# Half of a projection split behind the convolution units, two output projections interleaved, in a hybrid S5 and short-convolution layer on eight cores

## Chip and metric

One Trainium2 chip, all 8 cores, one launch. Each core computes 128 of the 1024 positions of the sequence. The time is device microseconds of the slowest core, lower is better.

## What is computed

The reference, cut to what matters here (D = 1024, S = 512, 1024 positions, float32):

```
h = rms_norm(x) ; proj = h @ w_in
u_ssm | g_ssm | xc | bc | cc | g_conv | r_ssm | r_conv = split(proj)
y  = s5_ssm(u_ssm)                      # 32 groups x 16 channels, 64 complex states each
y  = gelu(y);  y = y * sigmoid(y @ w_glu + b_glu);  y = y * silu(g_ssm)
yA = y @ w_ssm_out
z  = bc * causal_dwconv3(cc * xc) * silu(g_conv)
yB = z @ w_conv_out
merged = sigmoid(r_ssm) * yA + sigmoid(r_conv) * yB
x  = x + rms_norm(merged @ w_o)
x  = x + rms_norm((p @ w_ple) * sigmoid(x @ w_ple_gate))
```

## The kernel before

All weights stream through SBUF once per core, in "units" of 128 x 1024 floats (512 KB). `UNITS` is their order, and SP issues their DMAs in that order into a ring of 14 buffers (`raw`, RAW = 14). SP waits before each until the unit 14 earlier has left its buffer. The PE, VectorE (DVE) and ScalarE (ACT) programs are lists written out by hand, each running in order, with semaphores between them.

There are three ways to multiply a unit. **Channel units** (`channel_unit`, L1340: gc, gs, bc, xc, cc, glu) and **native rows** (`native_rows`, L1352: the second half of rc and both halves of rs) use float32 matmuls straight from `raw`; the profile has two records for each such matmul. **Split units** (`natural_unit`, `three`, L1312 to L1314: the first half of rc, and all of co, so, wo, ple and gate) use three fp32r matmuls for each product: hi x hi, hi x lo, lo x hi. For those, ACT writes the high part of the unit (`hi_upto`, L514) and DVE subtracts it from `raw` (`lo_piece`, L750) for the low part. Both walk one list, `PIECES`, in its order. PE waits for the low part with `wait_lo`, and SP may refill the `raw` buffer when the low part is done. The parts of tail units lie in a ring of 9 pairs.

The names: rc and rs are the columns of `w_in` for the two merge gates (`sig_rc`, `sig_rs`), co is W_conv_out, so is W_ssm_out, wo is W_o. A unit ("rs", 1, kk) holds rows 256 kk to 256 kk + 255 of the second 512 columns. `hx` is the normed input, `hx_hi` and `hx_lo` its two parts.

DVE runs the state space part: `states(c)` for four channel tiles (L1067 to L1098: products from PSUM, a scan at L1085, products back), each 128x1024 and 128x512 operations in a chain. `y_in` and `y_out` make the GELU around an ACT sigmoid (`gelu`). For the convolution, `conv_product(pair)` multiplies cc and xc, ACT's `last_tap` starts the sum, `conv_taps` adds the other two taps and multiplies by `sg`, ACT's `conv_hi` writes the high part and `conv_lo` the low part; `cv_ready` then releases co units. `gate_product(half)` multiplies bc into `sg`. `y2` is the GLU product on DVE after ACT's sigmoid of the glu bank (L679), and `y2_hi` and `y2_lo` its parts; `y2_ready` releases so units.

PE before: gc, the transposes and the earlier blocks' states, gs, the inputs of the scan, rc, rs, with `first_outputs` after unit ("rs", 1, 2), bc, the xc and cc pairs with `outputs(2)` and `outputs(3)` between, glu, then co and so of half 0, co and so of half 1 with the first `merged_transposes` inside, wo, ple, six small matmuls on `ones` (`keep_clock`, IN_WAIT), the transposes of `x1`, and gate. After wo, ACT squares the two banks, and DVE makes the norm:

```
dve.wait_ge(rows_loaded, 48)       # post_row, x_own and ple_row, 16 each
normed_product(0) ... residual(part)
```

Of the kernel before, what the change touches and what calls it, by code (L numbers as in the profile page):

```python
# [35 lines left out]
def unit_list():  # L36
# [4 lines left out]
    for name in ("rc", "rs"):  # L41
        units += natural(name, 0, D) + natural(name, 1, D)
# [3 lines left out]
    units += channels("glu", KS // 2)  # L46
    for half in range(2):
        units += natural("co", half, D) + natural("so", half, SSM_W)
# [12 lines left out]
EARLY_SPLIT = natural("rc", 0, D)  # L61

# [15 lines left out]
def build_block(nc, first_in, x_slabs, x_blocks, x_rows, x_ext, x_nat, p_t, w_units, b_blk, b_pack, c_pack, post_norm,  # L78
# [13 lines left out]
    WARM_UP, IN_WAIT = 18, 6  # L92
# [6 lines left out]
    BANKS += [(("rs", 0), (2,)), (("y", 0), (3,)), (("bu", 1), (4, 5, 6, 7)), (("rs", 1), (0,)), (("bc", 0), (1,))]  # L99
    BANKS += [(("bc", 1), (2,)), (("xc", 0), (0,)), (("cc", 0), (4,)), (("xc", 1), (5,)), (("cc", 1), (6,))]  # L100
    BANKS += [(("xc", 2), (7,)), (("cc", 2), (0,)), (("xc", 3), (1,)), (("cc", 3), (2,)), (("glu", 0), (3,))]
# [22 lines left out]
    PIECES += [(u, None) for u in EARLY_SPLIT]  # L124
# [6 lines left out]
    with ctx:  # L131
# [9 lines left out]
        HI_KB = [56, 64, 72, 80, 164, 88, 96, 160, 108]  # L141
        LO_KB = [60, 68, 76, 84, 168, 92, 100, 104, 112]
# [3 lines left out]
        hx_hi = at("hx_hi", 80, [P, KD, NT], f32r)  # L146
        hx_lo = at("hx_lo", 84, [P, KD, NT], f32r)
        early_hi = ring_hi[0:3] + [at("early_hi", 168, [P, 1024], f32r)]
        early_lo = ring_lo[0:3] + [at("early_lo", 172, [P, 1024], f32r)]
        wu_hi = at("wu_hi", 88, [P, KD, SSM_W], f32r)  # L150
# [124 lines left out]
        rows_loaded = sem("rows_loaded")  # L275
# [69 lines left out]
        def hi_lo(u):  # L345

            if u[0] == "wu":
                cols = slice(2 * u[1], 2 * u[1] + 2)
                return flat(wu_hi[:, cols, :]), flat(wu_lo[:, cols, :])
            if u in EARLY_SPLIT:  # L350
                return early_hi[u[2]][:], early_lo[u[2]][:]
            return ring_hi[ring_slot(u)][:], ring_lo[ring_slot(u)][:]
# [54 lines left out]
        def _(sp):  # L407
# [7 lines left out]
            for u in UNITS:  # L415
# [12 lines left out]
                if u == ("ple", 0, 0):  # L428

                    sp.wait_ge(state_ready, KS)  # L430
                    sp.dma_start(post_row[:], post_norm.partition_broadcast(P)).then_inc(rows_loaded, 16)
                if u == ("gate", 0, 2):
                    sp.dma_start(ple_row[:], ple_norm.partition_broadcast(P)).then_inc(rows_loaded, 16)
                if u == ("ple", 1, 0):
                    sp.dma_start(x_own[:], x_nat).then_inc(rows_loaded, 16)
# [5 lines left out]
                if n >= RAW:  # L441

                    before = UNITS[n - RAW]
                    if before[0] in SPLIT or before in EARLY_SPLIT:
                        wait_lo(sp, before)
                    else:
                        wait_used(sp, before)
# [33 lines left out]
        def _(act):  # L481
# [186 lines left out]
            hi_tail("co", 0, 3)
            conv_hi(2)
            xc_copy(3)  # L670
            hi_tail("co", 1, 0)
            last_tap(3)
            hi_tail("co", 1, 1)
            conv_hi(3)
            hi_tail("co", 1, 2)
# [5 lines left out]
            last.then_inc(glu_sig, 1)  # L681
            act.wait_ge(y2_done, 1)
# [31 lines left out]
        def _(dve):  # L714
# [352 lines left out]
            def states(c):  # L1067
# [18 lines left out]
                                     x.rearrange("p r i t -> p (r i t)"), 0.0, ALU.mult, ALU.add).then_inc(scan_done, 1)  # L1086
                dve.wait_ge(scan_done, c + 1)
# [52 lines left out]
            dve.wait_ge(hx_hi_done, 1)  # L1140
            V.tensor_tensor(hx_lo[:], hx[:, :, HALO:TX], hx_hi[:].bitcast(f32), ALU.subtract).then_inc(hx_split, 1)
# [4 lines left out]
            combine("a1", slice(0, 6, 2), slice(1, 6, 2))  # L1146
            combine("a2", slice(0, 7, 4), slice(2, 7, 4))
# [8 lines left out]
            states(2)  # L1156
# [5 lines left out]
            gate_product(0)  # L1162
            y_out(2)
            y_in(3)
            y_out(3)
            gate_product(1)
            dve.wait_ge(y1_ready, KS)
            dve.wait_ge(sgs_ready, 1)
# [18 lines left out]
            conv_lo(2)
            lo_tail("so", 0, 1)
            conv_product(3)
            lo_tail("co", 1, 0)  # L1190
            conv_taps(3)
            lo_tail("co", 1, 1)
            conv_lo(3)
            lo_tail("co", 1, 2)
# [35 lines left out]
            lo_tail("co", 1, 3)  # L1230
            merge_conv(0)
            lo_tail("so", 1, 1)
            merge_ssm(0)
# [8 lines left out]
            dve.wait_ge(rows_loaded, 48)  # L1242
# [26 lines left out]
            run(inverse_rms_column(rstd_o[:], ssq_o[:, 0:1], ssq_o[:, 1:2]), second_product())  # L1269
            for part in range(len(X_PARTS)):  # L1270
# [6 lines left out]
            lo_tail("gate", 1, 3)  # L1277
            for part, cols in enumerate(PARTS):
# [18 lines left out]
        def _(pe):  # L1297
# [199 lines left out]
            native_rows("rs", (0, 1), {(1, 2): first_outputs})  # L1497
            channel_units("bc", 0, KD, {2: lambda: outputs(1)})
            for pair in range(KD // 2):
                for name in ("xc", "cc"):  # L1500
                    for i in range(2):
                        channel_unit((name, 2 * pair + i), own_and_halo, KD, TX)
                    if (name, pair) == ("xc", 0):
                        outputs(2)
                    if (name, pair) == ("xc", 1):
                        outputs(3)
            pe.wait_ge(y1_ready, KS)
# [6 lines left out]
            for half in range(2):  # L1514
                o = opened(("co", half))
                for kk in range(KD // 2):
                    pe.wait_ge(cv_ready, kk + 1)
                    natural_unit(("co", half, kk), o, cv_hi, cv_lo, KD)
                    if half == 1 and kk == 2:
                        merged_transposes(0)  # L1520
                pe.wait_ge(y2_ready, 1)
                o = opened(("so", half))
                for kk in range(KS // 2):
# [135 lines left out]
```

## Time and profile before

| | |
|---|---|
| median of 3 runs | 219.07 us (218.09 to 243.01) |
| profiled execution | 218.55 us; the slowest core's span is 216.8 us (core 2) |
| spans of the eight cores | 215.4, 215.6, 216.8, 216.6, 215.6, 215.6, 215.0, 215.1 us |
| busy, core 2 | PE 96%, DVE 86%, ACT 46%, POOL 1% |
| DMA | 58.6 MB, mean 270 GB/s |
| mean granted TensorE clock | 0.988 to 0.994 |

Rows are of core 2, the slowest, unless a group names another. Times inside a trace count from the start of the core's span. The profiled execution's own time lies 1.75 us above the slowest span. The 243.01 was a disturbed run.

### The profile page before, as it was taken

The page shows a single profiled execution, that of the slowest core. Times are in us where ns is not written, and L with a number is a line of the kernel's source. Part 1 is how long each engine was busy: PE and PEld are TensorE (multiplying, and loading weights), DVE is VectorE, ACT ScalarE, POOL GpSimd, SP SyncE. Part 2 cuts the span into 40 slices and gives each one's busy share as a digit, 9 for nine tenths or more (in the row PEclk, how much of TensorE's full clock was granted, in tenths as well). Part 3 has the DMA queues.
Part 4 walks back from the last instruction along what each step waited for, and adds up shares of the span by engine and source line. Part 5 has one row for each costly group of instructions (what it writes and reads, how often), then busy time and mean ns, then how long its engine had stood idle before and what let it go on. Part 6 is the DMA issues. An engine that isn't in the chain of part 4 may idle for free.

```text
span 216.8 us, 3774 instructions; the slowest of 8 cores (215.0 to 216.8 us)
## 1 busy us (share of the span) xinstructions
PE 207.1 (96%) x1434; PEld 176.5 (81%) x1434; DVE 187.2 (86%) x392; ACT 99.6 (46%) x162; POOL 1.9 (1%) x9
## 2 busy tenths in 40 slices
PE   8999999999999999999999999999999999999950
PEld 8988888888999999744469999999997888886850
DVE  0787989999997699999999999786998999979953
ACT  3485778401859811052130100136667764758440
POOL 1000000100000000000000000000000000000000
PEclk9999999999999999999999999999999999999995
DMA  6999999999999389999988989899899999994002
GB/s 184 289 268 407 303 305 327 356 336 353 339 308 287 125 242 262 291 296 339 302 283 236 276 248 302 262 286 276 304 263 330 313 265 316 317 341 184 0 0 97
DMA packets 16866, 58.63 MB, mean 270 GB/s; under 512 B 1872, under 2 KB 2256, under 8 KB 16848
## 3 DMA queue, kind: packets, MB, share of 16 engines
q1 hardware_dynamic: 16704, 58.13, 85.1%
q8 instruction: 11, 0.18, 0.4%
q10 hardware_dynamic: 144, 0.26, 0.4%
q14 instruction: 7, 0.06, 0.1%
HBM read 57.86 MB, written 0.52 MB: 269 GB/s over the span
## 4 chain that ended last, share of the span: by engine, by line
PE 67%; DVE 17%; DMA 9%; ACT 3%; issue 2%; DVEq 0%; ACTq 0%; POOL 0%; SPq 0%; POOLq 0%
PE banks L1340 22%; PE banks L1352 10%; DMA ple_row<-in_ple_norm 9%; DVE ring_lo L750 8%; PE banks L1312 5%; PE banks L1314 5%; PE banks L1313 5%; PE banks L1379 3%; PE banks L1382 3%; PE banks L1385 3%; PE banks L1309 3%; PE banks L1427 3%; DVE cv L756 2%; PE banks L1411 2%; PE banks L1450 1%
## 5 line engine op out<-in xcount | busy, mean ns | idle before, releaser
L1340 PEld LDWEIGHTS banks<-hx,raw 128*128 128x128 f32 x576 | 65.1, 191 | 1.3 <-issue 1.1
L1340 PE MATMUL banks<-hx,raw 128*128 128x128 f32 (+1 forms) x576 | 65.9, 275 | 0.0
L750 DVE TENSOR_TENSOR ring_lo<-raw,ring_hi 128x1024 fp32r<-128x1024 f32 (+1 forms) x44 | 48.9, 1135 | 5.8 <-ACT ring_hi L514 5.5
L514 ACT ACTIVATE ring_hi<-raw 128x1024 fp32r<-128x1024 f32 (+1 forms) x44 | 41.7, 983 | 4.0 <-DMA raw<-in_w_units 2.8
L1352 PE MATMUL banks<-raw,hx 128*128 128x512 f32 x48 | 21.0, 594 | 0.0
L1352 PEld LDWEIGHTS banks<-raw,hx 128*128 128x128 f32 x48 | 9.0, 190 | 10.7 <-issue 10.5
L562 ACT ACTIVATE decay<-small 128x1016 f32<-128x1016 f32 x4 | 4.2, 1049 | 25.0 <-DVE rot L1085 15.0
L1312 PE MATMUL banks<-wu_hi,ring_hi 128*128 128x512 f32 x32 | 12.6, 392 | 0.0
L1314 PE MATMUL banks<-wu_hi,ring_lo 128*128 128x512 f32 x32 | 12.5, 390 | 0.0
L1313 PE MATMUL banks<-wu_lo,ring_hi 128*128 128x512 f32 x32 | 12.5, 389 | 0.0
L533 ACT ACTIVATE u_prior<-banks,rstd_u 128x512 f32<-128x512 f32 x7 | 4.3, 692 | 13.0 <-DVEq L960 13.0
L523 ACT ACTIVATE rows_x<-rows_x 128x1024 f32<-128x1024 f32 x8 | 8.4, 1060 | 3.1 <-DMA rows_x<-in_x_rows 3.0
L1309 PE MATMUL banks<-ones 128*128 128x128 f32 x48 | 8.7, 362 | 1.0 <-POOL ones L469 1.0
L1309 PEld LDWEIGHTS banks<-ones 128*128 128x128 f32 x48 | 8.5, 274 | 1.1 <-POOL ones L469 1.0
L1085 DVE TENSOR_TENSOR_SCAN rot<-decay,rot 128x1024 f32<-128x1024 f32 x4 | 9.2, 2292 | 0.1
L1379 PE MATMUL banks<-wu_hi,ring_hi 128*128 128x512 f32 x32 | 8.7, 392 | 0.0
L1382 PE MATMUL banks<-wu_hi,ring_lo 128*128 128x512 f32 x32 | 8.6, 389 | 0.0
L1385 PE MATMUL banks<-wu_lo,ring_hi 128*128 128x512 f32 x32 | 8.6, 389 | 0.0
L756 DVE SCALAR_TENSOR_TENSOR wu_lo<-raw,first_tile,wu_hi 128x512 fp32r<-128x512 f32 x8 | 6.0, 747 | 2.9 <-ACT wu_hi L498 2.9
L1312 PE MATMUL banks<-ring_hi,xt_hi 128*128 128x256 f32 (+1 forms) x24 | 8.1, 337 | 0.3 <-DVE ring_lo L750 0.2
L498 ACT ACTIVATE wu_hi<-raw,first_tile 128x512 fp32r<-128x512 f32 x8 | 5.7, 716 | 4.6 <-DMA raw<-in_w_units 4.6
L1313 PE MATMUL banks<-ring_lo,xt_hi 128*128 128x256 f32 (+1 forms) x24 | 7.6, 319 | 0.0
(199 smaller groups left out, 376.6 us busy)
## 6 DMA issues: line engine op xcount, KB each, us to landing
raw<-in_w_units SPq DMA_DIRECT2D x87, 512.0 KB, 6.7
rows_x<-in_x_rows SPq DMA_DIRECT2D x8, 512.0 KB, 13.0
raw<-in_x_blocks SPq DMA_DIRECT2D x4, 512.0 KB, 10.3
raw<-in_x_slabs SPq DMA_DIRECT2D x3, 512.0 KB, 9.1
hx<-in_x_ext SPq DMA_DIRECT2D x1, 520.0 KB, 13.0
b_c<-in_b_blk SPq DMA_DIRECT2D x1, 512.0 KB, 6.3
post_row<-in_post_norm SPq DMA_DIRECT2D x1, 512.0 KB, 15.2
x_own<-in_x_nat SPq DMA_DIRECT2D x1, 512.0 KB, 17.4
```

What stands on the lines that cost most here:

```text
L514: S.activation(hi[:, cols], raw_piece(piece), ACT.Copy).then_inc(hi_done, 1)
L750: return V.tensor_tensor(o, a, b, op)
L756: return V.scalar_tensor_tensor(out=o, in0=a, scalar=s, in1=b, op0=op0, op1=op1)
L1309: M.matmul(o[:, 0:P], ones[:], ones[:], start=True, stop=True)
L1312: M.matmul(o, s_hi, m_hi, start=first, stop=False)
L1313: M.matmul(o, s_hi, m_lo, start=False, stop=False)
L1314: return M.matmul(o, s_lo, m_hi, start=False, stop=last)
L1340: last = M.matmul(o[:, cols], w[:, at_k:at_k + P], moving(k), start=(k == 0), stop=(k == k_count - 1))
L1352: last = M.matmul(o, own(k), slot(u)[:, half_cols(j)], start=(k == 0), stop=(k == KD - 1))
L1379: M.matmul(o[b], x_hi[:, b, :], wu_hi[:, k, :], start=(k == 0), stop=False)
L1382: M.matmul(o[b], x_lo[:, b, :], wu_hi[:, k, :], start=False, stop=False)
L1385: last = M.matmul(o[b], x_hi[:, b, :], wu_lo[:, k, :], start=False, stop=(k == KD - 1))
```

## The change

- The four units ("rs", 1, kk) move in `UNITS` and on PE from before bc to behind the last cc pair, and become split units (`LATE_SPLIT`): ACT and DVE make their parts in buffers of their own (`late_hi`, `late_lo`), between the convolution steps.
- `first_outputs` runs after bc unit 1, and `outputs(1)` to `outputs(3)` move by some units. `gate_product(0)` and `(1)` move from behind `states(3)` to before and into `states(2)`.
- On PE and in `UNITS` the order becomes co half 0 (4 units), co half 1 units 0 and 1, so half 0, co half 1 units 2 and 3, so half 1 unit 0, the first merged transposes, so half 1 unit 1.
- On DVE, y2 comes right behind `conv_lo(3)`, with five splits fewer ahead of it.
- `hx_hi` and `hx_lo` get other places in SBUF, and are made later: `hx_hi` on ACT behind the early splits, `hx_lo` on DVE behind the first `combine`.
- `rows_loaded` becomes three semaphores: `post_loaded` ahead of the norm's first product, `own_loaded` ahead of the residual, `ple_row_loaded` ahead of the last stage. `ple_row` is loaded after all units. IN_WAIT goes from 6 to 2.

The diff, cut to its core:

```diff
+    units += natural("rc", 0, D) + natural("rc", 1, D) + natural("rs", 0, D)
...
+    units += natural("rs", 1, D) + channels("glu", KS // 2)
+    units += natural("co", 0, D) + natural("co", 1, D)[:2] + natural("so", 0, SSM_W)
+    units += natural("co", 1, D)[2:] + natural("so", 1, SSM_W)
...
+LATE_SPLIT = natural("rs", 1, D)
...
-    WARM_UP, IN_WAIT = 18, 6
+    WARM_UP, IN_WAIT = 18, 2
...
-                if u == ("gate", 0, 2):
-                    sp.dma_start(ple_row[:], ple_norm.partition_broadcast(P)).then_inc(rows_loaded, 16)
...
+            sp.dma_start(ple_row[:], ple_norm.partition_broadcast(P)).then_inc(ple_row_loaded, 16)
...
# ACT, behind decay_of(3)
             xc_copy(0)
+            gelu(1)
+            xc_copy(1)
+            hi_tail("rs", 1, 0)
             gelu(2)
+            last_tap(0)
+            last_tap(1)
+            hi_tail("rs", 1, 1)
+            conv_hi(0)
+            xc_copy(2)
+            hi_tail("rs", 1, 2)
+            conv_hi(1)
+            last_tap(2)
+            hi_tail("rs", 1, 3)
             gelu(3)
             hi_tail("co", 0, 0)
             conv_hi(2)
             xc_copy(3)
+            hi_tail("co", 0, 2)
+            last_tap(3)
+            hi_tail("co", 0, 3)
+            conv_hi(3)
             hi_tail("co", 1, 0)
+            sigmoid_gate("rs", 1)
             hi_tail("co", 1, 1)
...
# DVE
-            dve.wait_ge(hx_hi_done, 1)
-            V.tensor_tensor(hx_lo[:], hx[:, :, HALO:TX], hx_hi[:].bitcast(f32), ALU.subtract).then_inc(hx_split, 1)
             c_blocks()
...
             combine("a1", slice(0, 6, 2), slice(1, 6, 2))
+            dve.wait_ge(hx_hi_done, 1)
+            V.tensor_tensor(hx_lo[:], hx[:, :, HALO:TX], hx_hi[:].bitcast(f32), ALU.subtract).then_inc(hx_split, 1)
...
             y_in(0)
-            states(2)
+            gate_product(0)
+            states(2, lambda: gate_product(1))
...
             conv_product(0)
+            lo_tail("rs", 1, 0)
+            conv_product(1)
             conv_taps(0)
+            lo_tail("rs", 1, 1)
             conv_lo(0)
             conv_taps(1)
+            lo_tail("rs", 1, 2)
+            conv_lo(1)
+            conv_product(2)
+            lo_tail("rs", 1, 3)
+            y_in(3)
+            conv_taps(2)
+            y_out(3)
             lo_tail("co", 0, 0)
+            link(tt(sgs[:], y1[:], sgs[:], ALU.mult))
+            conv_lo(2)
             lo_tail("co", 0, 1)
+            conv_product(3)
             lo_tail("co", 0, 2)
+            conv_taps(3)
             lo_tail("co", 0, 3)
             conv_lo(3)
             dve.wait_ge(glu_sig, 1)
             V.tensor_tensor(y2[:], glu_gate[:], sgs[:], ALU.mult).then_inc(y2_done, 1)
+            lo_tail("co", 1, 0)
             dve.wait_ge(y2_hi_done, 1)
             V.tensor_tensor(y2_lo[:], y2[:], y2_hi[:].bitcast(f32), ALU.subtract).then_inc(y2_ready, 1)
...
+            lo_tail("so", 0, 1)
+            merge_conv(0)
+            lo_tail("co", 1, 3)
+            merge_ssm(0)
+            lo_tail("so", 1, 1)
...
-            dve.wait_ge(rows_loaded, 48)
+            dve.wait_ge(post_loaded, 16)
```

## Rows read from the trace of the kernel before

**Rows 1.** Windows, core 2: stretch, length, busy of each engine, clock, DMA share, GB/s

```profile
168.00:180.00 12.00, 12.00 (x56) 9.90 (x55) 11.79 (x13) 8.25 (x10) 0.00 (x0) 1.00 0.98 287
```

**Rows 2.** Timeline of PE, core 2: start, length, operation, idle before it

```profile
84.86 0.50 PE L1312 MATMUL banks<-ring_hi,hx_hi 128*128 128x512 f32 x1
...
90.43 7.03 PE L1352 MATMUL banks<-raw,hx 128*128 128x512 f32 x16
...
109.40 0.43 PE L1450 MATMUL banks<-s_r,c_cols 128*32 128x128 f32 x8
...
111.08 1.98 PE L1352 MATMUL banks<-raw,hx 128*128 128x512 f32 x4
112.90 5.52 PE L1340 MATMUL banks<-hx,raw 128*128 128x128 f32 x48
...
158.15 3.73 PE L1340 MATMUL banks<-y,raw 128*128 128x128 f32 x32
...
182.18 0.48 PE L1312 MATMUL banks<-ring_hi,m_hi 128*128 128x512 f32 x1
...
190.45 0.39 PE L1312 MATMUL banks<-ring_hi,pt_hi 128*128 128x512 f32 x1
```

**Rows 3.** Timeline of DVE, core 2, around the early splits

```profile
64.09 1.23 DVE L1141 TENSOR_TENSOR hx_lo<-hx,hx_hi 128x1024 fp32r<-128x1024 f32 x1
...
69.88 1.23 DVE L750 TENSOR_TENSOR ring_lo<-raw,ring_hi 128x1024 fp32r<-128x1024 f32 x1 [1.31 <-ACT ring_hi L514]
```

**Rows 4.** Timeline of DVE, core 2, the last two states and behind them

```profile
125.54 0.35 DVE L1128 SCALAR_TENSOR_TENSOR y<-u_f,first_tile,banks 128x128 f32<-128x128 f32 x1
...
126.66 1.22 DVE L750 TENSOR_TENSOR rot<-banks,turn_r 128x1024 f32<-128x1024 f32 x1
...
136.80 0.29 DVE L1138 TENSOR_TENSOR y<-y,gelu_part 128x128 f32<-128x128 f32 x1
...
137.92 0.68 DVE L1004 TENSOR_TENSOR sg<-banks,sg 128x512 f32<-128x512 f32 x1
```

**Rows 5.** Timeline of DVE, core 2, the convolution and y2

```profile
140.28 0.35 DVE L1128 SCALAR_TENSOR_TENSOR y<-u_f,first_tile,banks 128x128 f32<-128x128 f32 x1 [1.48 <-PE banks L1450]
...
143.81 1.26 DVE L756 SCALAR_TENSOR_TENSOR cv<-xcs,first_tile,cv 128x128 f32<-128x128 f32 x4 [0.33 <-ACT cv L596]
...
149.92 1.23 DVE L750 TENSOR_TENSOR ring_lo<-raw,ring_hi 128x1024 fp32r<-128x1024 f32 x1 [1.43 <-ACT ring_hi L514]
151.06 0.42 DVE L1172 TENSOR_TENSOR cv_lo<-cv,cv_hi 128x256 fp32r<-128x256 f32 x1
...
165.47 0.68 DVE L1196 TENSOR_TENSOR y<-glu_gate,sgs 128x512 f32<-128x512 f32 x1
166.85 0.69 DVE L1198 TENSOR_TENSOR y_lo<-y,y_hi 128x512 fp32r<-128x512 f32 x1 [0.70 <-ACT y_hi L683]
```

**Rows 6.** Timeline of DVE, core 2, from the merge to the end

```profile
183.09 0.69 DVE L1219 TENSOR_TENSOR m_lo<-banks,m_hi 128x512 fp32r<-128x512 f32 x1
...
191.73 0.69 DVE L1248 SCALAR_TENSOR_TENSOR og<-banks,post_row 128x512 f32<-128x512 f32 x1 [1.38 <-DMA ple_row<-in_ple_norm]
...
194.33 1.54 DVE L1254 SCALAR_TENSOR_TENSOR x<-og,rstd_o,x_own 128x256 f32<-128x256 f32 x3
...
212.05 1.54 DVE L1293 SCALAR_TENSOR_TENSOR e_val<-e_gain,rstd_e,x 128x512 f32<-128x512 f32 x3
```

**Rows 7.** Timeline of ACT, core 2: a last tap, a high part, the GLU sigmoid

```profile
142.98 0.69 ACT L596 ACTIVATE cv<-xcs,first_tile 128x128 f32<-128x128 f32 x2 [1.35 <-DVE xcs L1106]
...
148.84 1.04 ACT L514 ACTIVATE ring_hi<-raw 128x1024 fp32r<-128x1024 f32 x1
...
164.19 1.12 ACT L679 ACTIVATE glu_gate<-banks,first_tile 128x128 f32<-128x128 f32 x4
```

**Rows 8.** Timeline of DVE, core 3, the same stage as rows 6

```profile
193.56 1.54 DVE L1254 SCALAR_TENSOR_TENSOR x<-og,rstd_o,x_own 128x256 f32<-128x256 f32 x3
...
211.86 1.54 DVE L1293 SCALAR_TENSOR_TENSOR e_val<-e_gain,rstd_e,x 128x512 f32<-128x512 f32 x3
```

More of the change, by code:

```diff
@@ L123, in build_block @@
     PIECES += [(u, None) for u in UNITS if u[0] == "x"]
-    PIECES += [(u, None) for u in EARLY_SPLIT]
+    PIECES += [(u, None) for u in EARLY_SPLIT + LATE_SPLIT]
     PIECES += [(u, None) for u in UNITS if u[0] in TAIL]
@@ L505, in hi_upto @@
                         wait_side(act, ("e_t", G // 4 - 1))
+                    elif u in LATE_SPLIT:
+                        if u[2] == 0:
+                            wait_used(act, EARLY_SPLIT[-1])
+                        elif u[2] == 3:
+                            wait_side(act, ("out", KS - 1))
+                        else:
+                            act.wait_ge(state_ready, KS)
                     else:
@@ L513, in hi_upto @@
                                 wait_side(act, ("out", KS - 1))
+                            if n == RING:
+                                wait_used(act, LATE_SPLIT[0])
+                            if n >= TAIL_RING - 2:
+                                wait_used(act, LATE_SPLIT[-1])
                     S.activation(hi[:, cols], raw_piece(piece), ACT.Copy).then_inc(hi_done, 1)
@@ L636, in _ @@
                     hi_upto((EARLY_SPLIT[b // 2], None))
+            act.wait_ge(hx_ready, 1)
+            S.activation(hx_hi[:], hx[:, :, HALO:TX], ACT.Copy).then_inc(hx_hi_done, 1)
             silu_gc(1)
@@ L681, in _ @@
             last.then_inc(glu_sig, 1)
+            hi_tail("so", 0, 0)
             act.wait_ge(y2_done, 1)
@@ L1065, in c_blocks, with states @@
                         ins.then_inc(c_ready, 1)
-            def states(c):
+            def states(c, between=None):
                 q = slice(4 * c, 4 * c + 4)
@@ L1086, in states @@
                                      x.rearrange("p r i t -> p (r i t)"), 0.0, ALU.mult, ALU.add).then_inc(scan_done, 1)
+                if between:
+                    between()
                 dve.wait_ge(scan_done, c + 1)
@@ L1502, in _ @@
                         channel_unit((name, 2 * pair + i), own_and_halo, KD, TX)
-                    if (name, pair) == ("xc", 0):
+                    if (name, pair) == ("xc", 1):
                         outputs(2)
-                    if (name, pair) == ("xc", 1):
+                    if (name, pair) == ("xc", 2):
                         outputs(3)
+            o = opened(("rs", 1))
+            for u in LATE_SPLIT:
+                natural_unit(u, o, hx_hi, hx_lo, KD)
             pe.wait_ge(y1_ready, KS)
@@ L1512, in merged_transposes, with conv_out, ssm_out @@
                 transposes(("m_t", half), lambda i: sig_rc[:, 4 * half + i, :])
-            for half in range(2):
-                o = opened(("co", half))
-                for kk in range(KD // 2):
+            def conv_out(half, first, end):
+                o = opened(("co", half)) if first == 0 else ps(("co", half))
+                for kk in range(first, end):
                     pe.wait_ge(cv_ready, kk + 1)
                     natural_unit(("co", half, kk), o, cv_hi, cv_lo, KD)
-                    if half == 1 and kk == 2:
-                        merged_transposes(0)
+            def ssm_out(half, first, end):
                 pe.wait_ge(y2_ready, 1)
-                o = opened(("so", half))
-                for kk in range(KS // 2):
+                o = opened(("so", half)) if first == 0 else ps(("so", half))
+                for kk in range(first, end):
                     natural_unit(("so", half, kk), o, y2_hi, y2_lo, KS)
+            conv_out(0, 0, 4)
+            conv_out(1, 0, 2)
+            ssm_out(0, 0, 2)
+            conv_out(1, 2, 4)
+            ssm_out(1, 0, 1)
+            merged_transposes(0)
+            ssm_out(1, 1, 2)
             o_half = [opened(("wo", half)) for half in range(2)]
```

81 lines of the change are left out of this document (24 added, 57 removed).

## The prediction

> **What bounds the kernel now.** I read the page's busy shares first, then PE's timeline (does it pause?), then DVE's and ACT's beside it (how far ahead of PE are they?), then the same on other cores. PE runs on with hardly a pause from 84.86 to 190.45: what is taken off PE there would move the end, if the others keep up [rows 2]. Behind the convolution three resources are near full at once: in the 12 us from 168 PE is busy 12.00, DVE 11.79, and the DMA share is 0.98 [rows 1]. So PE's lead over DVE has to be read for each step. DVE ends the low part of the merge's second half at 183.78 (183.09 plus 0.69) [rows 6]. PE takes it for unit ("wo", 0, 2), two units of 1.37 us behind 182.18, at 184.9: DVE is 1.1 us ahead there, no more [rows 2]. Behind wo, everything to the end hangs on the norm's chain on DVE.
>
> **PE: the split saves 1.4 us.** A split half of 24 matmuls takes 5.57 us (84.86 to 90.43), with 0.1 of it start. A native half has 16 records at 0.43 each (rs's last four: 111.08 to 112.90 with its drain), 6.9 us [rows 2]. So 6.9 less 5.5, and 1.4 us is PE's part of the gain.
>
> **DVE: four low parts more.** One costs 1.14 us from start to start (149.92 to 151.06) [rows 5]: 4.56 us. ACT pays four times 0.95 to 1.04 [rows 7] and has room. The question of this change is whether DVE finds 4.56 us in its holes.
>
> **DVE: hx_lo later costs 1.14 us.** It ran at 64.09, ahead of c_blocks, and DVE then waited 1.31 us for ACT at 69.88 [rows 3]. Gone from there, it makes that wait 1.15 longer, since ACT's pace there is set by PE's blocks and not by hx_hi. Behind the first combine there is no hole: the combine, the first state and all four states run back to back. So 1.14 us lands on the chain to the states. PE needs hx_split at 84.86 and gets it about 84.75: at most 0.2 us lost [rows 2].
>
> **DVE: the gate products ahead.** Both (0.60 each; busy 0.68 [rows 4]) leave the stage behind states(3) and go into states(2), whose chain has no holes: states(3) ends 1.2 later and the work behind it is 1.2 shorter. PE has them ready: bc starts 6.9 and 1.7 us (outputs 0 and scan inputs, 109.40 to 111.08) earlier, at 104.5, and with those 1.7 put behind two bc units reaches bc's end at about 121. They go to nothing, except that a hole of 1.48 us that DVE had at 140.28 [rows 5] is gone as well, since PE's outputs(3) is then done early. A state takes 10.14 us (126.66 to 136.80), y_in with y_out 1.12 (125.54 to 126.66) [rows 4]. states(3) ends at 136.8 + 1.14 + 1.2 = 139.1.
>
> **PE's new order, if nothing stalls it.** bc and the pairs took 45.25 us (112.90 to 158.15), and hold 1.7 us more now: they end at 104.5 + 45.25 + 1.7, or 151.5. The late half ends at 157.0, glu (3.5) at 160.6, co half 0 at 166.1 [rows 2]. The late low parts and y1 are ready before, as the walk below shows.
>
> **DVE's walk from 139.1**, with 0.20 for y_out, 0.92 for y_in, 0.34 for a conv product or conv_lo, 1.65 for the taps with the product by sg (143.81 to 145.46), 1.14 for a low part, 0.60 for sgs [rows 4, 5]:
> - y_out, y_in(2), a wait of 0.4 for the sigmoid, y_out: 140.85. Product 0, low part, product 1, taps 0: 144.3.
> - Low part (0.25 wait), conv_lo, taps 1: 147.65. Low part, conv_lo, product 2: 149.45.
> - The fourth late low part waits for ACT, whose list puts last_tap(2) ahead of its high part, and that waits for product 2. Product, 0.6 for the two taps, 1.04 for the high part [rows 7]: a wait of 1.8. The nearest row is the 1.43 at 149.92, where conv_hi stands in the same place [rows 5]. Done at 152.4, needed by PE at 155.6.
> - y_in(3), taps 2, y_out, low part, sgs, conv_lo, low part, product 3, low part, taps 3, low part, conv_lo: 163.0. Taps 3 end at 161.6.
> - y2 waits for the glu sigmoid. ACT has, behind taps 3: conv_hi 0.3, a high part 0.95, rs's sigmoid 0.5, a high part 0.95, the four glu sigmoids 1.12 [rows 7], so 165.5. DVE idles 2.6 us. Taking y2 ahead of the splits gives nothing: y2 starts at 165.6, where it started at 165.47 [rows 5], and only five splits (co half 0, and the first of half 1 behind y2) stand where nine did.
> - y2_lo then starts at 167.4, 0.55 later than the 166.85 of before, with a low part between [rows 5].
>
> **Behind y2.** Before, 4 splits fewer were left at this point. Now DVE has 0.55 + 4.56 more, less some 0.45 of short waits that a late DVE no longer meets (an estimate; the one before y2_lo alone was 0.70, and is 0 with a low part in it) [rows 5]. Its second merged_lo starts at 183.09 + 4.65, some 187.7, and ends at 188.4 [rows 6]. PE meanwhile stops several times, for 0.3 to 1.4 us: at the fifth co unit (166.1, its low part comes at 167.5), at so half 1, at wo's first unit (181.2 for 179.1), at the second merged transposes. wo's last four units take 5.45 us from 188.6, so wo ends at 194.1 against 190.45: +3.65 [rows 2, 6]. The saved 1.4 us of PE are gone into these stops, and the 1.1 us of lead too.
>
> **The norm and the end.** The wait of 1.38 us for ple_row goes [rows 6]. Some 0.3 of it DVE would have waited anyway for ACT's squares, an estimate, so 1.1 us is gained: x1 started 3.88 us behind wo's end, and starts 2.8 behind it, at 196.9. post_row and x_own are issued about 170, and what is queued before them is the same. ple_row goes last. If the DMA moves the same bytes without a hole, it lands near 198, and it is first read at about 208. On core 3, 0.2 us behind, that wait was not there: x1 starts at 193.56 [rows 8]. But its stretch from x1 to the last product is 18.30 us where core 2's is 17.72 (212.05 less 194.33) [rows 6, 8]. Six matmuls of IN_WAIT cover that stretch's start, and with two PE is free when x1 comes: I take 17.72 for both. The last product starts on core 2 at 214.6, on core 3 at about 193.56 + 3.65 + 17.72, or 214.9. The slowest was 212.05: +2.85.
>
> **Sum.** 218.55 + 2.85 = 221.4 us. The median of the runs, 219.07, lies 0.5 above that execution, and the fastest 0.5 below, so I leave it at that. Bounds of what no row shows: DVE's waits (5.0 in the walk; the rows of before show 3.9 in that stretch, so 4 to 6) give 1 us to either side. The 1.1 us of ple_row counts fully on core 2 and not on core 3: 1 us to either side again. Together 219.4 to 223.4.
>
> **Rivals.**
> - *DVE keeps up.* If the wait for y2 fell away (2.6 us: the glu sigmoid comes from PE's 160.6 and not from ACT's list) and that of 1.8 as well, DVE would be level with before within 0.3, and PE would gain its share: between 218.55 - 1.4 - 1.1 = 216.0 and 218.4. For it speaks that four waits of before in this stage sum to 3.9 us, nearly the 4.56 added [rows 5]. Against it that both waits come out of the order of the lists, each DVE to ACT to DVE. 0.12.
> - *TensorE's clock falls.* PE now stops five times between 166 and 186. Before, the granted clock stood at 1.00 through 168 to 180 [rows 1], with PE never stopped for long. Should the stops bring it to its lower level, 1.2 instead of 2.4 GHz, from the merge to the transposes, wo and ple take 13.6 us where they took 8.2, of which some 5 are on the path: 226.5, slower by 3.4%. It decides only if the clock of 180 to 195 is well under 1.00. The Trainium skill has such a rule (TensorE: Matmul & The Clock Gate, "A second HAM failure mode: psum-queue depth-cycling"): TensorE idling briefly between groups of matmuls made the clock swing between both levels. By that rule this rival would come first. The trace speaks against: the stops are 1.4 us at most, with busy stretches between. 0.05.
> - *The late waits cost twice.* The gate weights: SP refills a buffer when a tail unit's low part is done, so late low parts make late issues, and with the DMA at 0.98 a hole in it can't be made up. The last gate unit is issued at 184 where the last was at 180.5. If it landed over 20 us later, the last splits would wait 1.4 us: 222.8. Inside the range. 0.08.
> - *The change doesn't act.* ACT or SP might hold back the late units so that PE waits at 151.5 for rs. Their buffers come free with units used before 132, so 0.02.
>
> **Chances.** The forecast case 0.73 and the gate weights 0.08 beside it, DVE keeps up 0.12, the clock 0.05, no action 0.02. A measurement of this kernel tells about 2%, 4.4 us, from no change: below 214.7, above 223.5. Faster 0.03, slower 0.10 (the clock and the upper edge of the forecast), same 0.87. The range leaves out the clock and most of the first rival: 218.5 to 223.6.
>
> **What would show it.** The late half: 24 matmuls in 5.5 us from about 151.5. DVE: a wait of about 1.8 before the fourth late split and of 2.6 before y2, with y2 at 165 to 166. PE stops at the fifth co unit, at so half 1, at wo's start and at the second merged transposes; wo ends 3 to 4 us later. No wait for ple_row. The prediction is wrong if y2 starts before 164, or if the states don't start 1.1 us later.

## The result, and the profile after

The changed kernel takes 220.80 us (median of 6 runs, 220.62 to 221.08); beside it the kernel before took 218.89 us (6 runs). The ratio is 1.0121 [1.0098, 1.0143]: slower by 1.2%, some 2.6 us (the two medians lie 1.9 apart), where 221.4 us was forecast. The ratios leave out executions over 1.5% above the fastest of their kernel, like the 243.01, and the medians have them. The profiled execution took 220.84 us with spans of 217.7 to 219.0 us; the slowest is core 5, and the granted clock of all cores is 0.988 to 0.993.

Busy time on core 5, from the page, and DVE's fullest stretch in the windows, to be held beside [rows 1]:

```profile
PE 205.1 (94%) x1434; PEld 175.7 (80%) x1434; DVE 190.8 (87%) x396; ACT 103.2 (47%) x166; POOL 1.9 (1%) x9
```

```profile
168.00:180.00 12.00, 11.33 (x50) 8.82 (x51) 11.96 (x14) 6.96 (x9) 0.00 (x0) 1.00 1.00 342
```

PE no longer fills this stretch (11.33 of 12.00, where it had 12.00), and DVE does (11.96, from 11.79). By these shares the bound behind y2 has moved from PE to DVE.

DVE's timeline, core 5, the rows that answer to [rows 3 to 6]:

```profile
70.41 1.23 DVE L770 TENSOR_TENSOR ring_lo<-raw,ring_hi 128x1024 fp32r<-128x1024 f32 x1 [1.68 <-ACT ring_hi L531]
...
84.04 1.22 DVE L1168 TENSOR_TENSOR hx_lo<-hx,hx_hi 128x1024 fp32r<-128x1024 f32 x1
...
95.92 1.22 DVE L770 TENSOR_TENSOR rot<-banks,turn_r 128x1024 f32<-128x1024 f32 x1
...
139.51 0.29 DVE L1160 TENSOR_TENSOR y<-y,gelu_part 128x128 f32<-128x128 f32 x1
...
151.74 1.23 DVE L770 TENSOR_TENSOR late_lo<-raw,late_hi 128x1024 fp32r<-128x1024 f32 x1 [1.77 <-ACT late_hi L531]
...
166.06 0.69 DVE L1217 TENSOR_TENSOR y<-glu_gate,sgs 128x512 f32<-128x512 f32 x1 [2.43 <-ACT glu_gate L698]
...
187.95 0.68 DVE L1241 TENSOR_TENSOR m_lo<-banks,m_hi 128x512 fp32r<-128x512 f32 x1
...
194.22 0.68 DVE L1271 SCALAR_TENSOR_TENSOR og<-banks,post_row 128x512 f32<-128x512 f32 x1
...
197.32 1.54 DVE L1277 SCALAR_TENSOR_TENSOR x<-og,rstd_o,x_own 128x256 f32<-128x256 f32 x3
...
215.04 1.54 DVE L1318 SCALAR_TENSOR_TENSOR e_val<-e_gain,rstd_e,x 128x512 f32<-128x512 f32 x3
```

The two waits of the walk are there (1.77 for ACT's fourth late high part, 2.43 for the glu sigmoid), the wait for `ple_row` is gone.

PE's timeline, core 5: the late half, glu, the four stops, the start of ple, beside [rows 2]:

```profile
151.73 0.48 PE L1337 MATMUL banks<-late_hi,hx_hi 128*128 128x512 f32 x1
...
157.29 3.73 PE L1365 MATMUL banks<-y,raw 128*128 128x128 f32 x32
160.77 0.48 PE L1337 MATMUL banks<-ring_hi,cv_hi 128*128 128x512 f32 x1
...
168.03 0.47 PE L1337 MATMUL banks<-ring_hi,cv_hi 128*128 128x512 f32 x1 [1.56 <-DVE ring_lo L770]
...
177.37 0.47 PE L1337 MATMUL banks<-ring_hi,y_hi 128*128 128x512 f32 x1 [0.53 <-DVE ring_lo L770]
...
181.82 0.47 PE L1337 MATMUL banks<-ring_hi,m_hi 128*128 128x512 f32 x1 [1.00 <-DVE m_lo L1241]
...
185.81 0.66 PE L1427 MATMUL banks<-ident,sig_rc 128*128 128x128 f32 x4 [1.01 <-DVE sig_rc L1236]
...
194.51 0.39 PE L1337 MATMUL banks<-ring_hi,pt_hi 128*128 128x512 f32 x1
```

The stops sum to 4.1 us.

**Reading small steps.** In one execution the cores lie up to 1.6 us apart, before any edit acts, and that is as much as most edits here are worth. The first early split's low part on DVE (69.88 in [rows 3], 70.41 above) makes a good zero: its mean over the eight cores is 69.50 before and 69.48 after. Counted from it, what follows is the same on all cores of a kernel to some 0.05 us. On this clock, from the timelines of the eight cores:

| from the first early low part, us | before, core 2 | before, core 3 | after, all cores |
|---|---|---|---|
| the scan's inputs are first read | 24.38 | 24.38 | 25.5 |
| last `s_i` of the states | 66.20 | 66.19 | 68.4 |
| y2 | 95.59 | 95.58 | 95.6 |
| wo ends (ple starts) | 120.57 | 120.58 | 124.1 |
| x1 | 124.45 | 123.39 | 126.9 |
| last product | 142.17 | 141.69 | 144.6 |

So: hx_lo adds 1.1 and the gate products 1.1; at y2 the kernels are level again, since five of the tail's low parts fewer stand ahead of it and four late ones more; 3.5 are lost between y2 and wo's end, and 0.6 (core 3) to 1.1 (core 2) won behind it.

### The profile page after: what moved, and what is told of

Same layout as the page of the kernel before. It is cut to its first block, busy times and chain, and to the rows that moved or that the text cites. A ratio compares the mean times of both kernels' runs of the same rounds, so it can differ in the third digit from the quotient of the medians.

```text
span 219.0 us, 3793 instructions; the slowest of 8 cores (217.7 to 219.0 us)
## 1 busy us (share of the span) xinstructions
PE 205.1 (94%) x1434; PEld 175.7 (80%) x1434; DVE 190.8 (87%) x396; ACT 103.2 (47%) x166; POOL 1.9 (1%) x9
## 4 chain that ended last, share of the span: by engine, by line
PE 64%; DVE 22%; DMA 6%; issue 4%; ACT 2%; SPq 1%; DVEq 0%; ACTq 0%
PE banks L1365 31%; DVE ring_lo L770 10%; PE banks L1337 7%; PE banks L1377 6%; PE banks L1339 6%; PE banks L1338 6%; DMA raw<-in_w_units 6%; PE banks L1452 3%; PE banks L1436 2%; DVE wu_lo L776 1%; DVE small L776 1%; SPq L461 1%; PE banks L1475 1%; PE banks L1462 1%; DVE small L773 1%
## 5 line engine op out<-in xcount | busy, mean ns | idle before, releaser
L1377 PE MATMUL banks<-raw,hx 128*128 128x512 f32 x32 | 13.9, 592 | 0.0
L1377 PEld LDWEIGHTS banks<-raw,hx 128*128 128x128 f32 x32 | 6.1, 190 | 7.3 <-issue 7.2
L597 ACT ACTIVATE gelu_part<-gelu_part 128x128 f32<-128x128 f32 x4 | 1.2, 311 | 16.1 <-DVE gelu_part L1154 16.1
L1337 PEld LDWEIGHTS banks<-wu_hi,ring_hi 128*128 128x128 f32 x32 | 6.0, 188 | 2.6 <-DVE ring_lo L770 1.4
L1337 PE MATMUL banks<-ring_hi,cv_hi 128*128 128x512 f32 x16 | 6.5, 405 | 1.7 <-DVE ring_lo L770 1.6
L1339 PE MATMUL banks<-ring_hi,xt_lo 128*128 128x256 f32 (+1 forms) x24 | 7.6, 318 | 0.0
```

The source lines that it names most:

```text
L1337: M.matmul(o, s_hi, m_hi, start=first, stop=False)
L1339: return M.matmul(o, s_lo, m_hi, start=False, stop=last)
L1377: last = M.matmul(o, own(k), slot(u)[:, half_cols(j)], start=(k == 0), stop=(k == KD - 1))
```

## The experiments

In several variants some cores show a lower granted clock from about 189 us to the end; the last section has that. Where it happened, a second number gives the cores whose mean clock was 0.985 or more. "Offset" is the start of the last product counted as above, on those cores (144.6 after, 141.7 to 142.2 before).

**1. The row semaphores alone.** The kernel before, with three semaphores, `ple_row` last, and IN_WAIT 2.

```diff
-                if u == ("gate", 0, 2):
-                    sp.dma_start(ple_row[:], ple_norm.partition_broadcast(P)).then_inc(rows_loaded, 16)
...
+            sp.dma_start(ple_row[:], ple_norm.partition_broadcast(P)).then_inc(ple_row_loaded, 16)
...
-            dve.wait_ge(rows_loaded, 48)
+            dve.wait_ge(post_loaded, 16)
...
-    WARM_UP, IN_WAIT = 18, 6
+    WARM_UP, IN_WAIT = 18, 2
```

> The kernel before, with only the semaphore split, ple_row behind all units and IN_WAIT 2. My theory: the wait of 1.1 to 1.5 us for ple_row on some cores and the 0.6 us behind the six matmuls on the others go: 0.6 to 1.1 us less on the slowest core, 217.8 to 218.3 us, ratio 0.995 to 0.997, and x1's start to the last product 17.7 us on every core. Rival (what comes behind takes it up): 218.9, ratio 1.000.

Measured: 217.18 us (12 runs), ratio 0.9952 [0.9929, 0.9974], offset 141.1 on every core. DVE, core 3, answering to [rows 8]:

```profile
193.34 1.54 DVE L1255 SCALAR_TENSOR_TENSOR x<-og,rstd_o,x_own 128x256 f32<-128x256 f32 x3
...
211.06 1.54 DVE L1296 SCALAR_TENSOR_TENSOR e_val<-e_gain,rstd_e,x 128x512 f32<-128x512 f32 x3
```

17.72 us between the two where there were 18.30: the shorter IN_WAIT gives 0.6 on a core that never waited for `ple_row`. On core 2 the offset fell by 1.05. This part of the change is a gain, and the rest loses 3.5 us (141.1 to 144.6).

**2. hx's parts made early again.** The changed kernel, with hx_hi and hx_lo at their old place and time.

```diff
-        hx_hi = at("hx_hi", 136, [P, KD, NT], f32r)
-        hx_lo = at("hx_lo", 164, [P, KD, NT], f32r)
+        hx_hi = at("hx_hi", 80, [P, KD, NT], f32r)
+        hx_lo = at("hx_lo", 84, [P, KD, NT], f32r)
...
# DVE
+            V.tensor_tensor(hx_lo[:], hx[:, :, HALO:TX], hx_hi[:].bitcast(f32), ALU.subtract).then_inc(hx_split, 1)
             c_blocks()
```

> The changed kernel, with hx_hi and hx_lo back at their place and time of before (ahead of c_blocks on DVE), all else as changed. My theory (DVE's chain sets the end): the 1.14 us that hx_lo cost on the chain to the states comes back in full, states(3) ends near 138.0, y2 starts 1.1 us earlier, 219.7 us or a ratio to before of 1.003. Rival (the waits of DVE behind the states take the 1.1 us up): y2 as in the changed kernel, 220.8 us, 1.009.

Measured: 220.63 us, ratio 1.0108 [1.0082, 1.0134]. By the median hardly a gain, but 22 of its 48 core spans are of cores at the lower clock; the median span of the others is 217.15 us, against 218.5 of the changed kernel's cores. Offset 143.5: 1.12 earlier, for the 1.14 expected. DVE on core 6 (full clock), the zero and y2:

```profile
69.00 1.23 DVE L773 TENSOR_TENSOR ring_lo<-raw,ring_hi 128x1024 fp32r<-128x1024 f32 x1 [0.67 <-ACT ring_hi L533]
...
163.50 0.69 DVE L1220 TENSOR_TENSOR y<-glu_gate,sgs 128x512 f32<-128x512 f32 x1 [2.42 <-ACT glu_gate L701]
```

y2 at 94.50 on this clock instead of 95.6, behind an unchanged wait of 2.42. DVE's chain from the states on passes the full 1.1 us to the end.

**3. The late half native again, in its new place.** No high or low parts for it.

```diff
-            o = opened(("rs", 1))
-            for u in LATE_SPLIT:
-                natural_unit(u, o, hx_hi, hx_lo, KD)
+            native_rows("rs", (1,), {})
```

and the four `hi_tail("rs", 1, kk)` and `lo_tail("rs", 1, kk)` out of ACT's and DVE's lists.

> The changed kernel with rs's second half still behind the pairs, but as float32 matmuls from raw: no high and low parts for its four units. My theory (DVE sets the end): the 4.56 us of low parts and the 1.8 us of wait go, but glu then comes 1.4 us later from PE (162.0), so y2 starts at 163.4 instead of 165.6 and everything behind is 2.2 us earlier: 218.6 us, ratio 0.999. Rival (PE sets the end, the split itself is a gain): 1.4 us of PE more, 222.2 us, ratio 1.015.

Measured: 220.51 us, ratio 1.0096 [1.0075, 1.0117]; cores at full clock 217.1 us, offset 143.3, 1.3 earlier and not the 2.2 expected. PE and DVE on core 5:

```profile
150.63 7.03 PE L1368 MATMUL banks<-raw,hx 128*128 128x512 f32 x16
157.50 2.73 PE L1356 MATMUL banks<-y,raw 128*128 128x128 f32 x23
...
179.34 0.47 PE L1328 MATMUL banks<-ring_hi,m_hi 128*128 128x512 f32 x1 [1.00 <-DVE m_lo L1232]
```

```profile
162.50 0.69 DVE L1208 TENSOR_TENSOR y<-glu_gate,sgs 128x512 f32<-128x512 f32 x1 [4.82 <-ACT glu_gate L693]
...
172.19 0.69 DVE L1223 TENSOR_TENSOR sig_rs<-banks,sig_rs 128x512 f32<-128x512 f32 x1 [0.97 <-PE banks L1330]
```

A native half takes 6.87 us, a split one 5.56 (151.73 to 157.29 above): PE's saving is 1.3. Yet the kernel without the split is 1.3 us the quicker. With 4.56 us off DVE, y2 comes 2.4 earlier (2.2 was expected), as its wait grows to 4.82. The other 1.1 us is lost behind y2: from y2 to the second merged_lo it takes 22.96 us where the changed kernel takes 21.89, and 0.97 of that is a wait of DVE in `merge_ssm(0)` for PE's so half 0. The stop of 1.00 at wo's first unit stays.

**4. ACT: the fourth late high part ahead of `last_tap(2)`**, to take the wait of 1.77 away.

```diff
-            last_tap(2)
             hi_tail("rs", 1, 3)
+            last_tap(2)
```

> The same kernel as e4_hi_first (the high part of the fourth late unit ahead of last_tap(2) on ACT), for a chip at a clock near 1.00. My theory: DVE's wait of 1.8 us before that low part goes; taps 3 end 1.8 us earlier and with them ACT's list behind conv_hi(3), so y2 starts 1.8 us earlier, near 164.0 on a core like the ones seen: undisturbed cores 216.7, 219.0 us, ratio 1.003. Rival (a new wait takes it, since conv_taps(2) then waits for last_tap(2)): under 0.6 us, 220.2 or more.

Measured: 220.20 us, ratio 1.0061 [1.0037, 1.0085]; cores at full clock 216.6 us, offset 142.7, 1.9 earlier for the 1.8 expected. DVE, core 5, the fourth late low part and y2:

```profile
150.41 1.21 DVE L770 TENSOR_TENSOR late_lo<-raw,late_hi 128x1024 fp32r<-128x1024 f32 x1
...
164.70 0.69 DVE L1217 TENSOR_TENSOR y<-glu_gate,sgs 128x512 f32<-128x512 f32 x1 [2.42 <-ACT glu_gate L698]
```

The wait of 1.77 is gone, and y2, still waiting 2.42 for the sigmoid, comes 1.9 earlier. The sigmoid stands in ACT's list behind `conv_hi(3)`, so it moved with DVE's chain.

**5. ACT: the glu sigmoids straight behind `conv_hi(3)`.** In the changed kernel three other operations stand between the two (core 5):

```profile
162.19 0.42 ACT L619 ACTIVATE cv_hi<-cv 128x256 fp32r<-128x256 f32 x1 [1.07 <-DVE cv L1144]
162.51 1.05 ACT L531 ACTIVATE ring_hi<-raw 128x1024 fp32r<-128x1024 f32 x1
163.47 0.58 ACT L591 ACTIVATE sig_rs<-banks 128x512 f32<-128x512 f32 x1
163.94 1.05 ACT L531 ACTIVATE ring_hi<-raw 128x1024 fp32r<-128x1024 f32 x1
164.89 1.13 ACT L698 ACTIVATE glu_gate<-banks,first_tile 128x128 f32<-128x128 f32 x4
```

PE ended glu at 160.77, and the sigmoid came 4.1 us later: `conv_hi(3)`, which itself waited for DVE, stood ahead of it until 162.5, and then three operations of 2.4 us together.

```diff
             conv_hi(3)
-            hi_tail("co", 1, 0)
-            sigmoid_gate("rs", 1)
-            hi_tail("co", 1, 1)
             act.wait_ge(columns_loaded, 16)
             wait_main(act, ("glu", 0))
...
             last.then_inc(glu_sig, 1)
-            hi_tail("so", 0, 0)
+            hi_tail("co", 1, 0)
             act.wait_ge(y2_done, 1)
             S.activation(flat(y2_hi[:]), flat(y2[:]), ACT.Copy).then_inc(y2_hi_done, 1)
+            sigmoid_gate("rs", 1)
+            hi_tail("co", 1, 1)
+            hi_tail("so", 0, 0)
```

> The changed kernel, with ACT's list alone changed: the glu sigmoids right behind conv_hi(3), then one high part, then y2_hi; rs's sigmoid and two high parts follow. My theory: the wait of 2.4 us before y2 goes, y2 starts near 163.2 and y2_lo near 165.2, and PE's stops shrink by as much; a wait of 0.3 comes for the next high part: 218.7 to 218.9 us, ratio 0.999. Rival (the number of splits left is what counts, not the wait): under 0.5 us, 220.3 us or more, ratio 1.007 or more.

Measured: 219.85 us, ratio 1.0072 [1.0052, 1.0092]; cores at full clock 216.5 us, offset 142.8, 1.8 earlier for some 2 expected. DVE and PE, core 5:

```profile
162.00 0.69 DVE L1217 TENSOR_TENSOR y<-glu_gate,sgs 128x512 f32<-128x512 f32 x1
```

```profile
178.33 0.47 PE L1337 MATMUL banks<-ring_hi,m_hi 128*128 128x512 f32 x1 [1.00 <-DVE m_lo L1241]
```

y2 no longer waits at all and comes 2.4 earlier; 1.8 of that reaches the end.

**6. All three together, on a chip that was clocked lower.** `e6_both` has the edits of 4 and 5. `e7_reordered` has those, hx's parts early, and the next splits moved to where they fill DVE's holes (a tail goes through its list up to the unit named, so ("co", 1, 1) makes two parts). Beside `e6_both`:

```diff
# ACT
             conv_hi(3)
+            hi_tail("co", 1, 1)
             wait_main(act, ("glu", 0))
...
             last.then_inc(glu_sig, 1)
+            hi_tail("so", 0, 0)
             S.activation(flat(y2_hi[:]), flat(y2[:]), ACT.Copy).then_inc(y2_hi_done, 1)
             sigmoid_gate("rs", 1)
# DVE
             conv_lo(3)
+            lo_tail("co", 1, 1)
             dve.wait_ge(glu_sig, 1)
...
-            lo_tail("co", 1, 0)
+            lo_tail("so", 0, 0)
             dve.wait_ge(y2_hi_done, 1)
```

> As e6_both, with hx_hi and hx_lo early again, and two high parts ahead of the glu sigmoids and two low parts ahead of y2, where both engines waited for PE's glu. My theory: DVE has 5 us more in hand, PE runs from glu (160.6) to wo's end without a stop, 28.8 us as before, and sets the end: undisturbed cores 4.5 us shorter than the changed kernel's, 1.4 us shorter than the kernel before with only its rows split (e3_before_rows), whose undisturbed cores had 214.9. Rival 1 (DVE still sets it): as e6_both less 1.1. Rival 2 (the clock: with PE dense the granted clock falls to 0.81 from 185): 1.7 us of it are lost again on the slowest core.

These kernels ran on a chip whose eight cores had a mean granted clock of 0.88 to 0.89 in the profiled execution of the changed kernel. There the kernel before took 238.98 us, and the changed kernel 237.08: ratio 0.9905 [0.9874, 0.9936]. The edit of 4 gave 0.9909 [0.9878, 0.9940], both of ACT's 0.9926 [0.9901, 0.9951], all three 0.9923 [0.9892, 0.9953]. On cores at full clock `e6_both` had been expected 2.9 us shorter than the changed kernel and `e7_reordered` 4.5; here neither is shorter at all. The changed kernel on core 0 of that chip, a window, DVE's waits, and PE's stop at wo, which was 1.00 (the one at the transposes, 1.01, is 0.58):

```profile
168.00:180.00 12.00, 12.00 (x63) 10.72 (x62) 5.71 (x9) 7.84 (x14) 0.00 (x0) 0.81 0.96 290
```

```profile
158.10 1.23 DVE L770 TENSOR_TENSOR late_lo<-raw,late_hi 128x1024 fp32r<-128x1024 f32 x1 [1.77 <-ACT late_hi L531]
176.25 0.69 DVE L1217 TENSOR_TENSOR y<-glu_gate,sgs 128x512 f32<-128x512 f32 x1 [6.26 <-ACT glu_gate L698]
187.62 0.69 DVE L1232 TENSOR_TENSOR sig_rs<-banks,sig_rs 128x512 f32<-128x512 f32 x1 [2.66 <-PE banks L1339]
```

```profile
194.77 0.52 PE L1337 MATMUL banks<-ring_hi,m_hi 128*128 128x512 f32 x1 [0.36 <-DVE m_lo L1241]
```

DVE runs as fast as ever and PE at 0.81 of its speed, so DVE is 5.71 busy of 12 and PE 12.00. PE is the bound again, and DVE's order counts for nothing: all four kernels are within their intervals of each other. The same change is 1.2% slower at 1.00 and 0.9% faster at 0.88. How much of the 0.9% is the split's isn't shown: the edit of experiment 1 alone, worth 0.5% at full clock, didn't run on this chip.

**7. The same kernel on a chip at full clock**, with the changed kernel beside it once more (220.68 us, ratio 1.0115 [1.0087, 1.0143]).

> The same kernel as e7_reordered, on this chip. If its clock stays near 1.00: my theory (DVE's order costs the changed kernel its gain) gives undisturbed cores 4.5 us shorter than the changed kernel's, 213.9, and 216.3 us if no core is disturbed, ratio 0.990. Rival 1 (DVE still sets the end): 217.0 on undisturbed cores. Rival 2 (the clock falls to 0.81 at the end on some cores): 1.7 us more on the slowest core, ratio 0.998. If the clock is at 0.81 for most of the run, as on the last chip: level with the changed kernel.

Measured: 218.15 us (12 runs), ratio 1.0001 [0.9984, 1.0019], offset 141.9: 2.7 earlier where 4.5 was expected. DVE and PE on core 5:

```profile
162.32 0.69 DVE L1220 TENSOR_TENSOR y<-glu_gate,sgs 128x512 f32<-128x512 f32 x1
...
171.40 0.69 DVE L1235 TENSOR_TENSOR sig_rs<-banks,sig_rs 128x512 f32<-128x512 f32 x1 [1.86 <-PE banks L1342]
```

```profile
178.56 0.48 PE L1340 MATMUL banks<-ring_hi,m_hi 128*128 128x512 f32 x1 [1.00 <-DVE m_lo L1244]
```

y2 is 3.2 earlier and waits for nothing. But DVE's list behind it now runs into `merge_ssm(0)` before PE has ended so half 0: a wait of 1.86 us, the one that was 0.97 in experiment 3, with low parts behind it that PE needs, so that PE's stop of 1.00 stays, and one of 1.01 at the second merged transposes. The wait is of the size of the 1.8 us that are missing; experiment 8 takes it away.

**8. DVE's list behind y2 put in the order in which PE asks.** As 7, with three swaps: so half 1's low part ahead of `merge_ssm(0)`, `merge_ssm(1)` ahead of the low part of unit ("wo", 1, 1), and `merged_lo(1)` ahead of that of ("wo", 1, 2).

```diff
-            merge_ssm(0)
             lo_tail("so", 1, 1)
+            merge_ssm(0)
...
-            lo_tail("wo", 1, 1)
             merge_ssm(1)
+            lo_tail("wo", 1, 1)
-            lo_tail("wo", 1, 2)
             merged_lo(1)
+            lo_tail("wo", 1, 2)
```

> e7_reordered with three exchanges on DVE's list: the low parts of so half 1 ahead of merge_ssm(0), merge_ssm(1) ahead of the low parts of wo's second pair, merged_lo(1) ahead of those of its third. In e7 DVE waited 1.86 us in merge_ssm(0) for PE's so half 0 (which the interleaved order ends at 171.3), with its low parts queued behind the wait, and PE then stopped 1.0 us before wo and 1.0 at the second merged transposes. My theory (DVE's order still sets the end, not PE's work): the wait is filled, both stops go, wo ends at 188.9 instead of 191.1, and og's first product is then held by DVE's own low parts until 190.2: x1 starts 1.3 us earlier, undisturbed cores 214.2, 216.8 us, ratio to before 0.994. Rival 1 (the moved low parts make PE stop at wo's units instead): within 0.4 us of e7, ratio 0.999. Rival 2 (a lower clock at the end on some cores, or a chip at 0.81 throughout): the slowest cores' clock will show it.

Measured: 217.39 us, ratio 0.9931 [0.9910, 0.9952], offset 140.6 to 140.8. It beats both kernels, the one before by 0.7% and the changed one by 1.9% (0.9931 over 1.0121, each measured against the kernel before on its own chip). DVE and PE, core 5:

```profile
177.47 0.69 DVE L1244 TENSOR_TENSOR m_lo<-banks,m_hi 128x512 fp32r<-128x512 f32 x1 [0.85 <-ACT m_hi L609]
...
182.51 0.69 DVE L1244 TENSOR_TENSOR m_lo<-banks,m_hi 128x512 fp32r<-128x512 f32 x1 [0.16 <-ACT m_hi L609]
```

```profile
178.42 0.47 PE L1340 MATMUL banks<-ring_hi,m_hi 128*128 128x512 f32 x1 [0.22 <-DVE m_lo L1244]
...
190.04 0.39 PE L1340 MATMUL banks<-ring_hi,pt_hi 128*128 128x512 f32 x1
```

The wait of 1.86 is gone; of PE's four stops one of 0.22 is left, and wo ends at offset 119.3, where it was 120.6 before and 124.1 after: 1.3 us ahead of the kernel before, as much as the split saves on PE. Some 0.8 of it goes again to seven low parts in a row that hold DVE until 191.07, ahead of the norm's first product (x1 starts 3.6 behind wo's end, not 2.8).

The fair neighbour of this kernel is experiment 1, which has the row semaphores and the shorter IN_WAIT too. Against it the last product comes 0.5 us earlier (140.6 for 141.1), and the ratios to the kernel before, 0.9931 [0.9910, 0.9952] and 0.9952 [0.9929, 0.9974], overlap. So most of the 0.7% comes from the edit of experiment 1, and what the split and the new orders add to it is 0.5 us by the traces and not clear of noise by the times. No run has the mended orders without the split, so what it is worth alone in them isn't shown.

## Why the prediction was right

The forecast was 221.4 us, and the time is 220.8. In the order of its steps:

- **PE saves 1.4.** It saves 1.3: the late half took 5.56 us from 151.73, a native one in its place 6.87 (experiment 3). By the offset it began at 81.3, forecast 81.6; the prediction's 104.5 for bc's start is 104.3 by its own terms (112.90 less 6.9 and 1.7).
- **hx_lo costs 1.14.** The scan's inputs are read 1.13 later on every core, and hx_lo put back gives 1.12 at the end (experiment 2).
- **The gate products cost 1.2 in the states.** The last `s_i` comes 2.19 later; less 1.13 that gives 1.06. states(3) ended at 139.51 on core 5, forecast 139.1 for core 2, where it was 138.2: core 2's zero lay 0.8 earlier this time.
- **The walk.** Waits of 1.77 and 2.43, forecast 1.8 and 2.6. y2 by the offset at 95.6, forecast 95.7. Both waits are worth 1.8 to 1.9 us at the end (experiments 4 and 5), and both come out of ACT's list.
- **Behind y2.** From y2 to the second merged_lo 21.89 us, forecast 22.1; 17.62 before [rows 5, 6]. PE stopped at the four places named, for 0.53 to 1.56, forecast 0.3 to 1.4. wo ended 3.5 later by the offset, forecast 3.65.
- **The norm and the end.** x1 came 2.81 behind wo's end, forecast 2.8, and the last product 17.72 behind x1 on all cores, forecast 17.72. The two parts are worth 1.05 on core 2 and 0.6 on core 3, forecast 1.1 and 0.6.
- **The sum.** The slowest last product came at 215.04, forecast 214.9; by the offset at 144.6, forecast 144.7. What I held constant and was not is the stretch from there to the end of the span: 4.75 us on core 2 before, 3.96 on core 5 after. That stretch, mostly the store of the output, varied from 3.96 to 4.75 over the cores of both executions. So the profiled execution rose by 2.29 us and not by 2.85, while the ratio says 2.6.

**The rivals.** *TensorE's clock falls:* it did not. Core 5 has 1.00 in every window from 168 to 210, through four stops of 0.5 to 1.6 us, so the rule of the Trainium skill weighed there (TensorE: Matmul & The Clock Gate, "A second HAM failure mode: psum-queue depth-cycling") did not act on stops like these. *The late waits cost twice:* from 140 us to the end neither PE nor DVE nor ACT waits for a DMA on any core. *DVE keeps up:* it did not. With both waits gone and hx's parts early the time is 218.15 (experiment 7), inside that rival's 216.0 to 218.4, and 217.39 with DVE's list mended behind y2 as well. The rival's own condition, both waits gone and nothing else, is `e6_both`, which never ran at full clock. *The change doesn't act:* PE didn't stop ahead of the late half.

**What failed** are expectations behind the prediction. Experiment 3 was priced as if all behind y2 moved with y2 (2.2). It gave 1.3: y2 came 2.4 earlier, and 1.1 was lost behind it, 0.97 in DVE's wait for PE in `merge_ssm(0)`. Experiment 7 was priced as if PE would run from glu to wo's end without a stop (4.5). It gave 2.7, since the same wait, 1.86 by then, came last.

**The cause:** PE's 1.3 us could be had only if four more low parts fit into DVE's holes. Ahead of y2 the holes didn't shrink: from the end of states(3) to y2, the waits that DVE's timeline marks sum to 4.2 us before (core 2: 1.48, 0.38, 0.33, 0.32, 1.43, 0.23) and to 4.6 after (core 5: 0.38, 1.77, 2.43). Most of the old ones were filled, and ACT's order made the 1.77 and the 2.43, 4.2 us together. Shown by: each of the two removed gives 1.8 to 1.9 us, and with all the orders mended the changed kernel's 1.2% slower turns into 0.7% faster, with the same operations on all engines. Of the 0.7%, 0.5% is what the edit of experiment 1 gives alone.

## What to carry to other kernels

When work moves from a full engine to the next fullest, walk that engine's list item by item, and for each wait ask what stands ahead of the releasing operation in the third engine's list: here ACT had 2.4 us of other work ahead of a sigmoid that DVE waited for, and the order of ACT's and DVE's lists decided between +1.2% and -0.7%. Compare the mended kernel with one that has the change's other gains too: beside experiment 1, little of the 0.7% is left. Count times from an early instruction of each core before comparing kernels: steps of 0.05 us become visible where spans differ by 1.6. And gains of waits taken away one by one don't add up; run the combination.

## What the runs showed of the hardware that was not expected

**Some cores end at a clock of 0.81.** In experiments 2, 3 and 5 on one chip some cores of every execution had a lower mean clock, in experiment 4 on another chip some cores in three of its six executions. The cores of experiment 2's profiled execution:

```profile
core 0: 219.4 us, clock 0.970
...
core 5: 218.8 us, clock 0.967
core 6: 216.6 us, clock 0.993
core 7: 217.0 us, clock 0.995
```

The windows from 180 of its core 0, then of its core 6:

```profile
180.00:188.00 8.00, 6.25 (x29) 4.93 (x29) 7.96 (x10) 5.34 (x7) 0.00 (x0) 1.00 1.01 343
190.00:200.00 10.00, 9.96 (x44) 8.12 (x43) 8.42 (x19) 5.38 (x11) 0.00 (x0) 0.81 0.66 241
...
180.00:188.00 8.00, 6.99 (x33) 5.51 (x32) 7.96 (x9) 5.34 (x7) 0.00 (x0) 1.00 1.02 348
190.00:200.00 10.00, 9.75 (x46) 7.18 (x44) 9.26 (x21) 6.99 (x12) 0.00 (x0) 1.00 0.49 177
```

0.81 is neither of the clock's two levels (1.2 and 2.4 GHz) but lies between, at some 1.94 GHz, and it cost 1.3 us to the last product (offset 144.8 against 143.5). It came in pairs of neighbouring cores (0 and 1, 2 and 3, and so on), one to three pairs at a time and not the same in each run. On the chips at full clock no such pair was in any execution that the ratios use of the kernel before, the changed kernel, or experiments 1, 7 and 8, though experiment 8 kept PE busier (11.78 of the 12 us from 168) than experiment 2 (11.12 on core 0), and the kernel before busier still (12.00) [rows 1]: how busy PE is doesn't decide it alone. What does stays open.

The Trainium skill (TensorE: Matmul & The Clock Gate, "Seeing it yourself") tells of a limit to 13/16 of the clock for a whole die once three of its cores run dense matmuls. The figure agrees with 0.81. The place does not: on the chips at full clock all eight cores kept a mean of 0.984 or more in most executions, and a fall often took two cores of a die and left the other two.

**Chips differ.** The same kernel before took 218.06, 218.27 and 218.90 us (medians) on three chips and 238.98 on a fourth, where core 0 of the changed kernel had 1.00 from 20 to 40 us, 0.94 from 60 to 80 and 0.81 from 140 to 200. No chip was measured at two times, so the chip and the hour aren't told apart.
